# Handing per-head row vectors to all partitions of an mLSTM stage: broadcast reads from DRAM replaced by matmuls into PSUM

**Profiler page.** How to read it: one execution, slowest core, us unless ns; L and a number is a source line. 1 busy time by engine, 2 the same in 40 slices (tenths; PEclk the granted TensorE clock), 3 DMA queues, 4 the chain that set the end, 5 groups by cost and what they waited for, 6 DMA issues and landing times.

```text
span 1918.3 us, 32261 instructions
## 1 busy us (share of the span) xinstructions
PE 1856.1 (97%) x13768; PEld 1661.2 (87%) x13768; DVE 1270.8 (66%) x1739; ACT 930.6 (49%) x1371; POOL 270.5 (14%) x198
## 2 busy tenths in 40 slices
PE   5999999999999999999999999999999999989998
PEld 2999877798999867999976689998998777889998
DVE  2854676667786666787555677856645766668874
ACT  1753345544564354555344455545643445435652
POOL 2100121002110122111111221202100220021111
PEclk9999999999999999999999999999999999989999
DMA  8565556856645767655574776456555647634551
GB/s 352 192 232 186 198 186 249 303 216 262 238 178 198 277 219 293 229 200 196 203 288 149 287 282 236 177 198 244 221 191 181 209 173 292 240 133 177 188 194 57
DMA packets 72544, 418.41 MB, mean 218 GB/s; under 512 B 12177, under 2 KB 18697, under 8 KB 24145
## 3 DMA queue, kind: packets, MB, share of 16 engines
q1 hardware_dynamic: 53856, 392.19, 54.9%
q10 hardware_dynamic: 18544, 24.17, 3.8%
HBM read 405.35 MB, written 10.95 MB: 217 GB/s over the span
## 4 chain that ended last, share of the span: by engine, by line
PE 88%; DVE 5%; POOL 2%; ACT 2%; issue 2%; DMA 1%; POOLq 0%; ACTq 0%; SPq 0%; DVEq 0%
PE ps L533 15%; PE ps L534 14%; PE ps L535 14%; PE ps L550 9%; PE ps L584 6%; PE ps L586 6%; PE ps L585 6%; PE ps L566 4%; PE ps L597 3%; PE ps L792 1%; DVE spl_lo L456 1%; DMA raw<-in_stream 1%; PE ps L776 1%; POOL hf L2177 1%; ACT Ea L1358 1%
## 5 line engine op out<-in xcount | busy, mean ns | idle before, releaser
L456 DVE TENSOR_TENSOR spl_lo<-raw,spl_hi 128x1024 fp32r<-128x1024 f32 x556 | 726.9, 1342 | 254.2 <-ACT spl_hi L445 253.4
L445 ACT ACTIVATE spl_hi<-raw 128x1024 fp32r<-128x1024 f32 x556 | 565.2, 1053 | 305.4 <-PE ps L586 160.4
L533 PE MATMUL ps<-H_hi,spl_hi 128*128 128x256 f32 x1920 | 549.5, 286 | 13.0 <-DVE H_lo L1608 11.4
L534 PE MATMUL ps<-H_lo,spl_hi 128*128 128x256 f32 x1920 | 545.4, 284 | 0.0
L535 PE MATMUL ps<-H_hi,spl_lo 128*128 128x256 f32 x1920 | 545.3, 284 | 0.0
L533 PEld LDWEIGHTS ps<-H_hi,spl_hi 128*128 128x128 f32 x1920 | 370.6, 193 | 33.6 <-issue 33.5
L534 PEld LDWEIGHTS ps<-H_lo,spl_hi 128*128 128x128 f32 x1920 | 370.8, 193 | 0.1
L535 PEld LDWEIGHTS ps<-H_hi,spl_lo 128*128 128x128 f32 x1920 | 370.6, 193 | 0.0
L584 PE MATMUL ps<-G_hi,spl_hi 128*128 128x256 f32 x704 | 199.2, 283 | 0.0
L585 PE MATMUL ps<-G_lo,spl_hi 128*128 128x256 f32 x704 | 199.2, 283 | 0.0
L586 PE MATMUL ps<-G_hi,spl_lo 128*128 128x256 f32 x704 | 199.2, 283 | 0.0
(11 more groups left out here) (237 smaller groups left out, 2773.5 us busy)
## 6 DMA issues: line engine op xcount, KB each, us to landing
raw<-in_stream SPq DMA_DIRECT2D x374, 1024.0 KB, 4.9
out_new_C<-c_stage ACTq DMA_DIRECT2D x16, 512.0 KB, 5.3
ada_b<-in_ada_b ACTq DMA_DIRECT2D x4, 768.0 KB, 9.6
E<-rows_out ACTq DMA_DIRECT2D x8, 256.0 KB, 4.4
Em<-rows_out ACTq DMA_DIRECT2D x8, 256.0 KB, 4.7
x<-in_x ACTq DMA_DIRECT2D x1, 1024.0 KB, 12.1
wide<-rows_out ACTq DMA_DIRECT2D x8, 128.0 KB, 5.2
cache<-in_na_cache ACTq DMA_DIRECT2D x1, 1024.0 KB, 8.3
```

Of the source, the lines that this page charges most:

```text
L445: act.activation(spl_hi[m % SPL][:, :], raw[r % RAW][:, h * HALF:(h + 1) * HALF], ACT.Copy).then_inc(S["hi_done"], 1)
L456: dve.tensor_tensor(spl_lo[m % SPL][:, :], raw[r % RAW][:, h * HALF:(h + 1) * HALF], spl_hi[m % SPL][:, :].bitcast(F32), ALU.subtract).the ...
L533: pe.matmul(out, w_hi, x_hi, start=st, stop=False, skip_group_check=True)
L534: pe.matmul(out, w_hi, x_lo, start=False, stop=False, skip_group_check=True)
```

**Timings so far.**

- time before, median of 3: 1919.09 us (1918.09 to 1920.12)
- the profiled execution: its time, and its span: 1920.12 us, 1918.3 us
- TensorE (PE) busy, share of span: 1856.1 us, 97%
- VectorE (DVE) busy: 1270.8 us, 66%
- ScalarE (ACT) busy: 930.6 us, 49%
- GpSimd (POOL) busy: 270.5 us, 14%
- chain that ended last: PE 88%, DVE 5%, POOL 2%, ACT 2%, issue 2%, DMA 1%
- mean granted TensorE clock: 0.987
- queue of ScalarE's transfers (q10): 18544 packets, 24.17 MB, 3.8% of 16 engines' span
- reads of `rows_out`, 8 each into E, Em, wide: 4.4, 4.7 and 5.2 us from issue to landing
- first head of layer 0: two mask additions (DVE): 0.75 us
- four exponentials of E (ACT), then two of Em: 1.28 us, 0.71 us
- Pw (POOL), one of 8: 1.30 us

**Computes.**

```python
b = jnp.cumsum(lfc, axis=-1)
a = b + m[..., None]
D = jnp.where(causal, b[..., :, None] - b[..., None, :] + ic[..., None, :], NEG_INF)
m_t = jnp.maximum(a, jnp.max(D, axis=-1))
w_inter = jnp.exp(a - m_t)
S = jnp.einsum('bhtk,bhsk->bhts', qc, kc) * jnp.exp(D - m_t[..., None])
...
den = w_inter * jnp.einsum('bhtk,bhk->bht', qc, n) + jnp.sum(S, axis=-1)
h = num / jnp.maximum(jnp.abs(den), jnp.exp(-m_t))[..., None]
```

**Modification.** The write to DRAM, the broadcast reads and the tile `wide` are gone. TensorE instead multiplies a column of the identity, broadcast to 128 columns, by RB (a 4-row matmul of 512 columns for each direction, into UP[0] and UP[1]) and by RBW (a 36-row matmul of 128 columns for each direction, into MISC). VectorE and ScalarE read the rows from PSUM. The new matmuls of a head stand in TensorE's program before the head's first `ml_v` tile, those of head 2 at the end of the first half. `denominators` waits until Em has been taken, since it overwrites UP[0].

```diff
@@ TensorE, mlstm @@
                     for t in range(8):
                         h, step = divmod(8 * half + t, 4)
+                        if step == 0 and h != 2:
+                            state_rows(j, h)
                         rows_stationary(n0 + 8 * half + t, lambda k, s: both(A_hi, A_lo)(2 * t + k, s),
                                         t == 0, t == 7)
                         if step == 1:
                             denominators(j, h)
+                    if half == 0:
+                        state_rows(j, 2)
...
                 pe.wait_ge(S["den_done"], 4 * (j + 1))
+                pe.wait_ge(S["em_done"], 8 * (j + 1))
                 gate_z(0)
...
+            def state_rows(j, h):
+
+                q = 4 * j + h
+                if h == 0:
+                    pe.wait_ge(S["row_dve"], ROW_DVE * (j + 1))
+                    pe.wait_ge(S["row_act"], ROW_ACT * (j + 1))
+                else:
+                    pe.wait_ge(S["den_done"], q)
+                    pe.wait_ge(S["em_done"], 2 * q)
+                    pe.wait_ge(S["qs_done"], q)
+                for d in range(2):
+                    r = slice(32 * d, 32 * d + MH)
+                    pe.matmul(UP[d][:, :], ident[r, 32 * d + h:32 * d + h + 1].to_broadcast([MH, P]), RB[r, :],
+                              start=True, stop=True)
+                for d in range(2):
+                    mm = pe.matmul(MISC[:, d * T:(d + 1) * T],
+                                   ident[0:36, 32 * d + h:32 * d + h + 1].to_broadcast([36, P]), RBW[0:36, :],
+                                   start=d == 0, stop=d == 1, skip_group_check=True)
+                mm.then_inc(S["bc_mm"], 1)
...
             def denominators(j, h):
 
                 q = 4 * j + h
-                if q:
-                    pe.wait_ge(S["den_done"], q)
+                pe.wait_ge(S["em_done"], 2 * q + 2)
                 pe.wait_ge(S["p_done"], q + 1)
@@ ScalarE, mlstm @@
-                    if g == 0:
-                        act.wait_ge(S["row_dve"], ROW_DVE * j + ROW_RB)
-                        act.wait_ge(S["row_act"], ROW_ACT * (j + 1))
-                        act.dma_start(rows_out[j, :, 0:2 * TOK], RB[0:36, :]).then_inc(S["rows_kept"], 16)
-                        act.dma_start(rows_out[j, :, 2 * TOK:2 * TOK + T], RBW[0:36, :]).then_inc(S["rows_kept"], 16)
...
-                act.wait_ge(S["rows_kept"], 32 * (j + 1))
-                act.wait_ge(S["st_mm"], 4 * (j + 1))
-                for h in range(2):
-                    state_rows(j, h)
...
-                        if half == 0 and t % 4 == 3:
-                            state_rows(j, 2 + t // 4)
...
-            def state_rows(j, h):
-
-                q = 4 * j + h
-                if h >= 2:
-                    act.wait_ge(S["den_done"], q - 1)
-                    act.wait_ge(S["p_done"], q - 1)
-                    act.wait_ge(S["qs_done"], q - 1)
-                pair = rows_out[j, h:h + 33:32, :]
-                for t, o, w in ((E, 0, TOK), (Em, TOK, TOK), (wide, 2 * TOK, T)):
-                    act.dma_start(v3(t[h % 2][:, :], w), pair[:, o:o + w].unsqueeze(0).to_broadcast([P, 2, w])
-                                  ).then_inc(S[("bc_even", "bc_odd")[h % 2]], 16)
@@ ScalarE, exps @@
-                    act.activation(Em[h % 2][:, d * TOK:(d + 1) * TOK], Em[h % 2][:, d * TOK:(d + 1) * TOK],
+                    act.activation(Em[h % 2][:, d * TOK:(d + 1) * TOK], UP[d][:, TOK:2 * TOK],
                                    ACT.Exp).then_inc(S["em_done"], 1)
@@ VectorE, arguments @@
-                dve.wait_ge(S[("bc_even", "bc_odd")[h % 2]], 48 * (q // 2 + 1))
+                dve.wait_ge(S["bc_mm"], q + 1)
+                if h >= 2:
+                    dve.wait_ge(S["p_done"], q - 1)
                 for d, mask in enumerate(("mask_f", "mask_b")):
-                    rows = v3(E[h % 2][:, d * TOK:(d + 1) * TOK], T)
-                    dve.tensor_tensor(rows, rows, sc(mask, 0, T).unsqueeze(1).to_broadcast([P, NS, T]),
+                    dve.tensor_tensor(v3(E[h % 2][:, d * TOK:(d + 1) * TOK], T), v3(UP[d][:, 0:TOK], T),
+                                      sc(mask, 0, T).unsqueeze(1).to_broadcast([P, NS, T]),
                                       ALU.add).then_inc(S["arg_done"], 1)
                 for d in range(2):
                     ins = dve.tensor_tensor(state_queries(h, d), state_queries(h, 1),
-                                            wide[h % 2][:, d * T:(d + 1) * T].unsqueeze(1).to_broadcast([P, 2, T]), ALU.mult)
+                                            MISC[:, d * T:(d + 1) * T].unsqueeze(1).to_broadcast([P, 2, T]), ALU.mult)
                 ins.then_inc(S["qs_done"], 1)
```

More of the change, by code:

```diff
@@ L336, in build @@
     RBW = sb("RBW", T, F32, rW + 2 * KB)
-    wide = [sb(f"wide{b}", 2 * T, F32, rW + 4 * KB + KB * b) for b in range(2)]
-    rows_out = nc.dram_tensor("rows_out", (2, 36, 2 * TOK + T), F32, kind="Internal").ap()
     tg, tv, sg, gt = ([sb(f"{name}{b}", 2 * TOK, F32, rX + 4 * KB * o + 2 * KB * b) for b in range(2)]
@@ L418, in build @@
         qk_evac st_mm st_evac v_evac_a v_evac_d
-        rows_kept bc_even bc_odd arg_done e_done em_done qs_done p_done den_mm den_done qs2_done qs_hi_done qs_lo_done pt_done var_done
+        bc_mm arg_done e_done em_done qs_done p_done den_mm den_done qs2_done qs_hi_done qs_lo_done pt_done var_done
         root_done hn_done ht_mm hc_done kw_done cn_mm cn_evac n_mm n_evac c_landed n_landed m_done m_landed
@@ L2229, in _ @@
             norm(2 * DEPTH, shift=False)
-ROW_ABS, ROW_C, ROW_G, ROW_RB, ROW_DVE = 1, 8, 13, 14, 15
+ROW_ABS, ROW_C, ROW_G, ROW_DVE = 1, 8, 13, 15
 ROW_ACT = 3
```

**Estimate beforehand.** TensorE was taken to bound the value stage; six heads at 1.3 us make 8 us, some tenths per head on top, about 10 us with overlap. Predicted 1929 us, range 1924 to 1936, slower 0.85.

**Outcome.**

| | before | after |
|---|---|---|
| median in the runs of this comparison | 1920.12 us (5 runs, 1918.09 to 1920.54) | 1931.64 us (5 runs, 1928.54 to 1932.46) |
| profiled execution: time, span | 1920.12, 1918.3 us | 1930.35, 1928.6 us |
| TensorE busy | 1856.1 us | 1868.6 us |
| value stages, layer 0 and layer 3 (profiled) | 107.77, 107.78 us | 115.43, 115.45 us |
| the rest of the span | 1702.75 us | 1697.72 us |

The account below looks back on a forecast made before the run.

Parts of the forecast that it names:

- the price of a head: Value stage: two 512-column and two 128-column matmuls add 1.3 us a head with overlap, 2.2 us one after the other.
- the work put on TensorE: Value stage: the added matmuls lie on the bounding engine; six heads pay in full, 8 us with overlap, 14.6 us without.
- the removed transfers give nothing: Value stage: the broadcast transfers ended no wait of TensorE, so taking them out gives nothing directly.
- The rival of the forecast: Weight stream: removed transfers held it up, its 6.4 us waits would go; about 1921 us with overlap, no separate chance given.
- the two long matmuls of a head overlap: Value stage: 512-column matmuls on different rows and banks run together, about 0.9 us a pair; held somewhat likelier.
- some tenths: Value stage: extra time per head for the first tile after the new matmuls, some tenths of a us on top.
- Head 2 was to cost nothing: Wait between the halves: head 2's matmuls fall into it and cost nothing, or 0.7 us in the serial case.
- Head 0 was priced like heads 1 and 3: Value stage: head 0 is among the six heads that pay in full, 1.3 us each with overlap.
- the case without overlap: Value stage: matmuls one after the other, six heads at 2.2 us and two at 0.7 us, 14.6 us.
- no new wait for the masks, exponentials and Pw would appear: Between new matmuls and denominators: two tiles, 11.2 us, cover that work, some 8 us with splits, so no new wait.

**Why the sign and the range were right, and the price of a head was not.**

The change made the kernel 12.1 us slower by the ratio (1.0063, 1.0052 to 1.0076). The forecast was 1929 us within 1924 to 1936, and the changed kernel took 1931.64 us. It counted for each of four heads in two layers two matmuls of 512 columns (the long pair) and two of 128 (the short pair).

**The main cause is the work put on TensorE, as forecast.** In the value stage (from the first score matmul to the first matmul of the heads) TensorE's tiles follow each other without a gap but for two waits of about 1 us, so matmuls added there lengthen it. With the matmuls added to the kernel before, and the transfers kept, it took 1932.14 us, 1.0073 times the time before (1.0059 to 1.0086). With both matmuls and transfers taken out, but for one matmul of a single column a head, the ratio was 1.0003 (0.9994 to 1.0012). In the changed kernel the value stages grew from 107.77 and 107.78 us to 115.43 and 115.45 us.

**That the removed transfers give nothing was right for the value stage, and not shown beyond it.** They ended no wait of TensorE there before, and the only wait that went away is that between the halves, which the new matmuls of head 2 fill. The rival of the forecast, that they held up the weight stream, did not come true: TensorE's waits on the stream were 6.4 us before and 7.8 us after. Outside of the value stages the changed kernel's profiled execution was 5.0 us shorter (1697.72 against 1702.75 us), where TensorE's work is the same. That doesn't go with the transfers: the kernel that kept them and had the matmuls added shows 1698.9 us there, and the one without them whose first long pair stood earlier shows 1703.2 us. The time up to the first score matmul of layer 0 shows the same: 194.91 us before, 193.42 us after, and 191.90 us with the transfers kept and the matmuls added. What moves this remainder from one execution to the next was not settled; it may hold a gain of a few microseconds from the lighter traffic, which these runs can't tell from zero.

**That the two long matmuls of a head overlap was right.** On different rows of the array the pair takes 1.06 us; with both on the same 36 rows it took 1.91 us, and the kernel 1938.00 us (1.0108, 1.0094 to 1.0122). The Trainium skill says as much on its page "TensorE: Matmul & The Clock Gate", section "Part 3: Packing small matmuls — row/col tiling": small matmuls that sit in different strips of 32 rows run concurrently in the array. The trace agrees, with 1.06 us against 1.91 us.

**The price of a head was set too low.** The forecast counted 1.3 us a head, 0.9 us for the long pair and 0.44 us for the short one, and "some tenths" on top for the tile behind them, and went from 8 to about 10 us without saying how much of the step was tenths. By the chain, heads 1 and 3 cost 1.96 us each: 1.06 us the long pair, 0.64 us the short pair, and 0.26 us more for the tiles. So the tenths were about right, and the two pairs were 0.36 us too low, 0.16 us in the long one and 0.2 us in the short one. The short pair took 0.45 us, as forecast, when the long pair ahead of it used the same 36 rows, and 0.64 us behind the long pair on 4 rows each. The change of rows is the likely reason, but the kernel with the same rows also took the overlap of the long pair away, so it isn't isolated.

**Head 2 was near the forecast, head 0 was missed.** Head 2 was to cost nothing; it fills the wait between the halves (1.41 us from tile to tile before, 1.70 us of matmuls after) and costs 0.25 us. Head 0 was priced like heads 1 and 3, but costs 3.49 us: the wait ahead of it, for the copies of K, grew by 0.19 us, its matmuls take 1.77 us, and the first two tiles take 12.69 us in place of 11.16 because TensorE's granted clock falls to a mean of 0.57 for 4 us. The forecast had no term for the clock. With the long pair moved in front of that wait the clock stayed at 1.00 in both layers of the profiled execution, each value stage was 2.7 us shorter, and the kernel took 1927.87 us (1.0051 times the time before, 1.0038 to 1.0063, which overlaps the interval of the change itself). So 3.49 + 1.96 + 0.25 + 1.96 = 7.66 us a layer, which is what the stage grew by, 15.3 us in both layers of the profiled execution; the forecast had 8 to 10.

**Why the time came out close all the same: in part luck.** The 15.3 us are those of one execution, in which the clock fell in both layers. The fall is worth about 1.5 us a layer and doesn't come each time: with the matmuls added to the kernel before, it came in layer 3 and not in layer 0, at the same wait. Without any fall the stages would have grown by about 15.3 - 3.1 = 12.2 us. Against the forecast's 10 us, the price was low by about 2 us without the fall, and by about 5 us with it in both layers. The remainder of the span, which the forecast took as fixed, was 5.0 us shorter in the changed kernel's profiled execution and hid that; it lay between 1697.7 and 1703.2 us in the profiled executions of all six kernels. The upper part of the range stood for the case without overlap (14.6 us, near 1934 us), which did not happen: the time fell into that part for other reasons.

**That no new wait for the masks, exponentials and Pw would appear was right.** Between the new matmuls and the denominators TensorE has no idle time in any head. In layer 0 Pw was finished 4.4 to 6.8 us after the new matmuls of its head, and the two tiles ahead of the denominators take 11.1 us or more.

**What to carry to other kernels.**

Taking out a transfer that nobody waits for gave back nothing here that could be told from zero, and the matmuls that replaced it cost about 12 us, as TensorE is the engine without gaps: price the new work on the bounding engine first, and ask of the old work only which wait it ended. Count a small matmul with what it does to its neighbours: here 0.2 us where 36-row matmuls followed 4-row ones, and 0.26 us on the tiles behind them. If such matmuls must go in, put them where the engine waits anyway; moving one pair of them into a wait gave 2.7 us a layer in the profiled execution, and 2 to 4 us in all by the measured times, which are not clear of the noise.

**What the runs showed of the hardware that was not expected.**

A wait of 1.05 us followed by 1.77 us of 4-row and 36-row matmuls could bring TensorE from 2.4 GHz to 1.2 GHz: the mean granted clock of the 4 us behind them was 0.57 in layer 0 of the changed kernel. In layer 3 of the kernel that kept the transfers it was 0.65, in layer 0 of the same execution 1.00, at the same wait. Over the three kernels that have the new matmuls of head 0 behind that wait (the change itself, the transfers kept, the long pair on the same rows) the clock fell in five of six layers, and earliest where the long pair took longest. It stayed at 1.00 at heads 1 to 3 of the changed kernel, as the lengths of their first two tiles show (11.14 and 11.15 us), where the same matmuls come without a wait, and in both layers of the kernel in which the wait was filled. The wait alone did not bring it in either layer: with one matmul of a single column behind it, the first two tiles took 11.10 and 11.11 us. That the wait and the few-row matmuls together bring the fall is the likely reading, but it is not proven; what decided between the two layers with the same work stays open. The page "TensorE: Matmul & The Clock Gate" of the Trainium skill, section "What's actually happening" in Part 1, ties the clock to how busy the array has been recently. The five falls, all behind the wait, agree with that.
